# Expert products in plain fp32 on column tiles, in place of hi/lo splits

## What was changed

The splits go. Each slot's weights are used as they land, in plain fp32, and the ring has 16 buffers, three of them where `Wh` lay. Of a slot, the 64 sample columns stand as stationary tile twice: two blocks of 512 weight columns go side by side, one to partitions 0 to 63 and one to 64 to 127 of a PSUM bank. The 16 prompt columns, padded with zeros to 32, stand four times, for four blocks. So a slot has four products on 64-column tiles and four on 32-column tiles. SiLU and product work on the sample as 128 x 512 and on the prompt as 64 x 512. In the down product the prompt's even and odd row blocks are summed apart, and ScalarE (`odd_half`) and VectorE (`y_prompt_rows`) add the two halves. For the last expert this stands after the sample's part.

The diff, cut to its core (most removed lines are left out, since the functions before stand above):

```diff
-NSLOT, NWH = 13, 4
+NSLOT, N_LOW = 16, 13
...
-LEAD = 3
-X_AT, H_AT = (1, 4), (2, 3)
+X_AT, H_AT = 3, 2
...
+GATE_B, UP_B, GU_P_B, HT_B, XT_B = 0, 1, 3, 2, (6, 7)
+SLQ = 96
+PR = 48
+def dn_banks(e):
+    return (4, 5) if e < NE - 1 else (0, 1)
...
+    wr = [at(f"wr{s}", [P, 2048], Dz + 8192 * s if s < N_LOW else Bz + 8192 * (s - N_LOW)) for s in range(NSLOT)]
+    assert 8192 * N_LOW <= 65536 + 40960
...
+    XB = 4 * KC * SLQ
+    XT = [at(f"XT{b}", [P, KC, SLQ], Fz + 8192 + b * XB) for b in range(2)]
+    HT = [at(f"HT{b}", [P, KC, SLQ], Fz + 8192 + (2 + b) * XB) for b in range(2)]
+    y_odd, y_sum = at("y_odd", [SL, D], Fz + 20480), at("y_sum", [SL, D], Fz + 24576)
...
+    assert XF_SLOT + 3 <= N_LOW
...
+    yh = [at("yh0", [SL, D], Bz + 24576, F32R), at("yh1", [SL, D], Dz + 8192 * XF_SLOT + 20480, F32R)]
+    yl = [at("yl0", [SL, D], Bz + 28672, F32R), at("yl1", [SL, D], Fz + 28672, F32R)]
...
+    gate_s, gate_p = at("gate_s", [P, H2], Cz + 12288), at("gate_p", [64, H2], Cz + 14336)
+    h_s, h_p = at("h_s", [P, H2], Cz + 16384), at("h_p", [64, H2], Cz + 18432)
...
             s = n % NSLOT
             if n == N_HOLD:
                 sp.wait_ge(gathered[0], 16)
+            if n == N_LOW:
+                sp.wait_ge(mod_used, 6 * KC)
             if n >= NSLOT:
                 sp.wait_ge(W_used, n - NSLOT + 1)
             if kind == "gu":
...
-        for n in range(W_POOL):
-            pool.wait_ge(W_hi, n + 1)
-            pool.tensor_tensor(Wl[n][:], wr[n][:], Wh[n][:].bitcast(F32), ALU.subtract).then_inc(W_lo, 1)
+        pool.wait_ge(lg_ps, CH)
+        for buf in (XT[0], XT[1], HT[0], HT[1]):
+            pool.memset(buf[:, :, SL:SLQ], 0.0).then_inc(zeroed, 1)
...
+        def x_copy(e):
+            act.wait_ge(x_t, 2 * e + 1)
+            act.activation(XT[e % 2][:, 0:4, 0:SL], x_bank(0).rearrange("p (k s) -> p k s", k=4), ACT.Copy).then_inc(xT_s[0], 1)
...
             if e == 0:
                 act.wait_ge(acc_out, 16 * CH)
             else:
...
+                act.wait_ge(gu_ok, 2 * e - 1)
+            act.activation(gate_s[:], bank(GATE_B), ACT.Silu).then_inc(act_ok, 1)
+            if e:
+                act.wait_ge(gu_ok, 2 * e)
+            act.activation(gate_p[:], bank(GU_P_B, rows=64), ACT.Silu).then_inc(act_ok, 1)
+        def hT_copy(e):
+            act.wait_ge(ht_ps, 2 * e + 1)
+            act.activation(HT[e % 2][:, :, 0:CAP_S].rearrange("p (a b) s -> p b a s", a=2),
+                           bank(HT_B).rearrange("p (b a s) -> p b a s", b=4, a=2), ACT.Copy).then_inc(hTs_ok, 1)
+        def odd_half(e):
+            act.wait_ge(W_used, DN_END[e] + 1)
+            if e:
+                act.wait_ge(y_ok, e)
+            b = dn_banks(e)[1]
+            for a in range(2):
+                act.activation(y_odd[CAP_S:SL, H2 * a:H2 * a + H2], PS[64 + 32 * a:64 + 32 * a + CAP_P, 512 * b:512 * b + 512],
+                               ACT.Copy, scale=g_slot[CAP_S:SL, e:e + 1]).then_inc(odd_ok, 1)
         act.activation(table_scr[:, 0:1], epsc[:], ACT.Silu)
...
+        act.wait_ge(zeroed, 6)
+        x_copy(0)
+        for n in range(len(ORDER)):
             for e in range(NE):
...
+                if n == GU_END[e]:
                     silu_gate(e)
...
+                if e + 1 < NE and n == GU0[e] + X_AT:
+                    x_copy(e + 1)
+                if n == GU_END[e] + H_AT:
+                    hT_copy(e)
+                if n == DN_END[e] and e < NE - 1:
+                    odd_half(e)
         act.activation(table_scr[:, 0:1], epsc[:], ACT.Sqrt)
         steps = [0]
...
+        act.wait_ge(W_used, len(ORDER) - 4)
+        act.activation(yh[0][0:CAP_S, :], ysc[0][0:CAP_S, :], ACT.Copy).then_inc(yh_ok, 1)
...
+            act.activation(yh[1][0:CAP_S, H2 * h:H2 * h + H2], ysc[1][0:CAP_S, H2 * h:H2 * h + H2], ACT.Copy).then_inc(yh_ok, 1)
+        odd_half(NE - 1)
+        act.wait_ge(y_ok, NE + 2)
+        act.activation(yh[1][CAP_S:SL, :], ysc[1][CAP_S:SL, :], ACT.Copy).then_inc(yh_ok, 1)
...
         last.then_inc(top_t, 1)
...
+        def x_transposes(e):
+            pe.wait_ge(gathered[e % 2], 16 * (e // 2 + 1))
+            for h in range(2):
+                if e:
+                    pe.wait_ge(xT_s[h], e)
+                else:
+                    pe.wait_ge(slot_ok, 2)
+                if h and e >= 2:
+                    pe.wait_ge(hTp_ok, e - 1)
+                for m in range(4):
+                    last = pe.transpose(x_bank(h)[:, m * SL:(m + 1) * SL], Xg[e % 2][:, (4 * h + m) * P:(4 * h + m + 1) * P],
+                                        ident[0:SL, 0:SL])
+                last.then_inc(x_t, 1)
+        def h_transposes(e):
+            pe.wait_ge(gu_ok, 2 * e + 1)
             if e:
...
+                pe.wait_ge(hTs_ok, e)
             else:
...
+                pe.wait_ge(mod_row, 4)
             for m in range(4):
...
+                last = pe.transpose(bank(HT_B, m * P, (m + 1) * P), h_s[:, m * P:(m + 1) * P], ident)
+            last.then_inc(ht_ps, 1)
+            pe.wait_ge(gu_ok, 2 * e + 2)
+            pe.wait_ge(xT_s[1], min(e + 2, NE))
+            if e:
+                pe.wait_ge(hTp_ok, e)
             for m in range(4):
...
+                last = pe.transpose(bank(XT_B[1], 4 * SL + m * PR, 4 * SL + (m + 1) * PR), h_p[0:PR, m * P:(m + 1) * P],
+                                    ident[0:PR, 0:PR])
             last.then_inc(ht_ps, 1)
         mod_group(5, U_G, range(5, KC))
         warm_top(2)
...
+        x_transposes(0)
+        pe.wait_ge(zeroed, 6)
         for n, (kind, e, k) in enumerate(ORDER):
...
+            s = n % NSLOT
+            w = wr[s]
+            pe.wait_ge(w_in_slot[s], 16 * (n // NSLOT + 1))
             if kind == "gu":
                 if k % 4 == 0:
...
+                    pe.wait_ge(xT_s[k // 4], e + 1)
+                if k == 0 and e:
+                    pe.wait_ge(gu_ok, 2 * e)
+                x = XT[e % 2][:, k, :]
+                for b, lo in ((GATE_B, 0), (UP_B, 1024)):
+                    for j in range(2):
+                        pe.matmul(PS[64 * j:64 * j + 64, 512 * b:512 * b + 512], x[:, 0:CAP_S],
+                                  w[:, lo + 512 * j:lo + 512 * j + 512], start=(k == 0), stop=(k == KC - 1))
+                for j in range(4):
+                    last = pe.matmul(PS[32 * j:32 * j + 32, 512 * GU_P_B:512 * GU_P_B + 512], x[:, CAP_S:SLQ],
+                                     w[:, 512 * j:512 * j + 512], start=(k == 0), stop=(k == KC - 1))
             else:
...
+                bs, bp = dn_banks(e)
+                if k == 0:
+                    pe.wait_ge(hTs_ok, e + 1)
+                    pe.wait_ge(hTp_ok, e + 1)
+                    if e and e < NE - 1:
+                        pe.wait_ge(y_ok, e)
+                for f in (2 * k, 2 * k + 1):
+                    lo = 1024 * (f % 2)
+                    for j in range(2):
+                        pe.matmul(PS[64 * j:64 * j + 64, 512 * bs:512 * bs + 512], HT[e % 2][:, f, 0:CAP_S],
+                                  w[:, lo + 512 * j:lo + 512 * j + 512], start=(f == 0), stop=(f == KC - 1))
+                for j in range(4):
+                    f, lo = 2 * k + j // 2, 1024 * (j // 2) + 512 * (j % 2)
+                    last = pe.matmul(PS[32 * j:32 * j + 32, 512 * bp:512 * bp + 512], HT[e % 2][:, f, CAP_S:SLQ],
+                                     w[:, lo:lo + 512], start=(k == 0), stop=(k == KC // 2 - 1))
             last.then_inc(W_used, 1)
...
+            if kind == "gu" and e + 1 < NE and k == X_AT:
+                x_transposes(e + 1)
+            for e_ in range(NE):
+                if n == GU_END[e_] + H_AT:
+                    h_transposes(e_)
         pe.wait_ge(y_ok, NE - 1)
         pe.wait_ge(hot_ok, 2)
         for c in range(CH):
             pe.wait_ge(acc_in[c], 16)
             if c == PC:
                 pe.wait_ge(z_ok, 1)
+            if FIN_BANK[c] == dn_banks(NE - 1)[0]:
+                pe.wait_ge(y_ok, NE + 2)
             out = [bank(FIN_BANK[c] + h) for h in range(2)]
             for h in range(2):
                 pe.matmul(out[h], ident, xf[:, c, 512 * h:512 * h + 512], start=True, stop=False)
+            rs = slice(0, CAP_S) if c < PC else slice(CAP_S, SL)
             if c == 0:
                 pe.wait_ge(yl_ok, 1)
                 for h in range(2):
...
+                    pe.matmul(out[h], hot[0][rs, :], yh[0][rs, 512 * h:512 * h + 512], start=False, stop=False)
+                    pe.matmul(out[h], hot[0][rs, :], yl[0][rs, 512 * h:512 * h + 512], start=False, stop=False)
+            if c == PC:
+                pe.wait_ge(yl_ok, 4)
             for h in range(2):
...
+                if c < PC:
+                    pe.wait_ge(yl_ok, 2 + h)
+                pe.matmul(out[h], hot[1][rs, c * P:(c + 1) * P], yh[1][rs, 512 * h:512 * h + 512], start=False, stop=False)
+                pe.matmul(out[h], hot[1][rs, c * P:(c + 1) * P], yl[1][rs, 512 * h:512 * h + 512],
```

(221 more changed lines are left out.)

## The computation

```python
def expert_choice_ffn(h, w_router, w_gate_up, w_down):
    B, N, D = h.shape
    cap = CAP_FACTOR * N // N_EXPERTS          # 64 for the sample, 16 for the prompt
    aff = jax.nn.softmax((h @ w_router).astype(jnp.float32), axis=-1)
    g, idx = lax.top_k(jnp.swapaxes(aff, 1, 2), cap)
    xs = jax.vmap(lambda hb, ib: hb[ib])(h, idx)
    gu = jnp.einsum('becd,edf->becf', xs, w_gate_up)       # w_gate_up: 16 x 1024 x 2048
    gate, up = jnp.split(gu, 2, axis=-1)
    y = jnp.einsum('becf,efd->becd', jax.nn.silu(gate) * up, w_down) * g[..., None].astype(h.dtype)
    return jax.vmap(lambda ib, yb: jnp.zeros((N, D), yb.dtype).at[ib.reshape(-1)].add(yb.reshape(-1, D)))(idx, y)
```

## Where the time went without the edit

| | |
|---|---|
| time, median of three | 929.23 us (927.48 to 930.04) |
| span of the profiled execution | 926.3 us |
| granted TensorE clock, mean | 0.987 of full |
| TensorE busy | 880.6 us, 95% |
| VectorE busy | 775.7 us, 84%, of it 432.6 us for the low parts of the weights (L1927) |
| ScalarE busy | 583.5 us, 63%, of it 367.4 us for the high parts (L912) |
| DMA | 272.80 MB, mean 294 GB/s |
| expert products, busy | gate and up 606.9 us in 1536, down 302.2 us in 768 |
| expert transposes, busy | L1375 14.5 us, L1388 14.1 us |

### One profiled run, no edit

The page is one execution under the profiler, slowest core; times in us unless marked ns, Lnnn a source line. Parts: engine busy times, 40 slices in busy tenths (PEclk is TensorE's granted clock), DMA queues, the critical chain, the costliest instruction groups (busy, mean ns, idle before and its releaser), DMA issues.

```text
span 926.3 us, 12681 instructions
## 1 busy us (share of the span) xinstructions
PE 880.6 (95%) x5127; PEld 625.9 (68%) x5127; DVE 775.7 (84%) x828; ACT 583.5 (63%) x606; POOL 159.5 (17%) x109
## 2 busy tenths in 40 slices
PE   6989999698899979999999999999999999999995
PEld 5779977466688865666666666666666666666663
DVE  4579654889789877898998998898998998898877
ACT  2365376756622236777777777777777777777752
POOL 0000300010011052002312311321320320320220
PEclk9999999999999988999999999999999999999998
DMA  9920540450086479999999999999999999999717
GB/s 338 389 92 6 206 183 1 183 183 2 4 319 255 185 317 363 379 416 389 402 403 389 388 412 391 388 415 385 385 416 381 377 414 381 382 401 391 253 14 204
DMA packets 59349, 272.80 MB, mean 294 GB/s; under 512 B 6728, under 2 KB 7036, under 8 KB 42908
## 3 DMA queue, kind: packets, MB, share of 16 engines
q1 hardware_dynamic: 50848, 245.33, 67.3%
q0 software_dynamic: 7536, 24.00, 9.2%
q10 hardware_dynamic: 908, 2.68, 0.8%
HBM read 257.99 MB, written 14.00 MB: 294 GB/s over the span
## 4 chain that ended last, share of the span: by engine, by line
PE 81%; DVE 8%; ACT 5%; DMA 3%; issue 2%; SPq 1%; ACTq 0%; DVEq 0%
PE PS L998 23%; PE PS L999 23%; PE PS L1000 23%; PE PS L1213 2%; PE PS L1197 2%; DMA w_qkv<-in_w_in 2%; PE PS L1236 1%; PE PS L1375 1%; PE PS L1388 1%; PE PS L1167 1%; DMA acc_scratch<-ysc,idx_u 1%; ACT WX L726 1%; ACT xnT L669 1%; PE PS L1021 1%; PE PS L1289 1%
## 5 line engine op out<-in xcount | busy, mean ns | idle before, releaser
L1927 DVE TENSOR_TENSOR Wl<-wr,Wh 128x2048 fp32r<-128x2048 f32 x190 | 432.6, 2290 | 52.2 <-ACT Wh L912 52.1
L912 ACT ACTIVATE Wh<-wr 128x2048 fp32r<-128x2048 f32 x192 | 367.4, 1915 | 69.6 <-PE PS L1000 69.5
L998 PE MATMUL PS<-Wh,Xh 128*80 128x512 f32 x512 | 203.3, 397 | 1.3 <-ACT gate_act L934 0.8
L1000 PE MATMUL PS<-Wl,Xh 128*80 128x512 f32 x512 | 201.9, 394 | 0.0
L999 PE MATMUL PS<-Wh,Xl 128*80 128x512 f32 x512 | 201.7, 394 | 0.0
L564 POOL DMA_INDIRECT acc_scratch<-ysc,idx_u x15 | 81.2, 5412 | 418.5 <-DVE ysc L1958 418.5
L1000 PEld LDWEIGHTS PS<-Wl,Xh 128*80 128x80 f32 x512 | 76.1, 149 | 42.5 <-issue 0.7
L998 PEld LDWEIGHTS PS<-Wh,Xh 128*80 128x80 f32 x512 | 76.2, 149 | 42.1 <-issue 1.9
L999 PEld LDWEIGHTS PS<-Wh,Xl 128*80 128x80 f32 x512 | 76.2, 149 | 39.7 <-issue 0.7
L998 PE MATMUL PS<-Wh,HTh 128*80 128x512 f32 x256 | 101.6, 397 | 0.0
L999 PE MATMUL PS<-Wh,HTl 128*80 128x512 f32 x256 | 100.4, 392 | 0.0
(11 more groups left out here) (314 smaller groups left out, 1226.3 us busy)
## 6 DMA issues: line engine op xcount, KB each, us to landing
wr<-in_w_gate_up SPq DMA_DIRECT2D x128, 1024.0 KB, 12.2
wr<-in_w_down SPq DMA_DIRECT2D x64, 1024.0 KB, 11.0
ring<-in_w_mod SPq DMA_DIRECT2D x24, 1024.0 KB, 10.2
ring<-in_w_in SPq DMA_DIRECT2D x4, 1024.0 KB, 11.4
ring<-in_w_out SPq DMA_DIRECT2D x4, 1024.0 KB, 6.6
w_qkv<-in_w_in SPq DMA_DIRECT2D x4, 768.0 KB, 14.1
h_scratch<-h POOLq DMA_DIRECT2D x5, 512.0 KB, 5.5
acc_scratch<-xt POOLq DMA_DIRECT2D x5, 512.0 KB, 5.9
```

The costliest lines, as they stand in the source:

```text
L912: act.activation(Wh[n % NWH][:], wr[s][:], ACT.Copy).then_inc(W_hi, 1)
L998: pe.matmul(out, w[0], x[0], start=first, stop=False)
L1000: return pe.matmul(out, w[0], x[1], start=False, stop=last)
L1927: dve.tensor_tensor(Wl[s][:], wr[s][:], Wh[n % NWH][:].bitcast(F32), ALU.subtract).then_inc(W_lo, 1)
```

## Forecast, written ahead of the run

TensorE was taken to bound the expert phase: 2.77 us a slot, 532 us in all, 19 us less. With about 2 and 4 us given back and 1 us gained, net 14 us less: 915 us, range 898 to 934 us.

## Measured

The kernel now needs 3.5% more time.

The changed kernel takes 961.65 us (959.43 to 962.25) where the kernel before takes 929.63 us in the same comparison: a ratio of 1.0346, with a 95% interval of 1.0323 to 1.0369. It is 3.5% slower. The profiled execution's span is 959.8 us, 33.5 us more than before.

A forecast was written before the change was run, and what follows sets the result against it.

The forecast's parts named there:

- three tile rounds of a slot: Expert products on TensorE: two 64-column pairs and one 32-column round of four, estimated 0.88 us each, 2.64 us a slot.
- price per round: Expert products, scaled from overlapping groups to 512 columns: at most 0.92 us a pair and 1.0 a round, estimated 0.88 each.
- strongest way to slower: Changing between 64- and 32-column tiles drains TensorE: 0.15 us lost on three rounds, 3.2 us a slot, about 995 us; slower 0.17.
- hi/lo splits: Weight splitting on ScalarE and VectorE in the expert phase: both wait for TensorE, so removing it gives nothing by itself.
- Column tiles: Expert products on TensorE: tiles overlap, 0.23 us a 64-column pair of 128 columns, at most 0.50 a 32-column round of 256.
- Transposes: TensorE in the expert phase: stay about as they are, at most 0.15 us a slot, taken as 0.13.
- Expert 1: Near the start of the expert phase: expert 1 now waits for the first SiLU and product, about 2 us given back.
- work behind the last expert product: End of the expert phase: prompt halves to be added, scaled and split, 0.7 us each pass, partly hidden, about 4 us.
- splits at the start: Start of the expert phase: the first weight splits go, 1 us gained.
- weight stream: Weight transfers by DMA in the expert phase: about 2.6 us a slot, 2.7 with gathers and scatters, just under TensorE's 2.77.

## Review

### Why the prediction was wrong

**What was predicted.** 915 us, 14 us faster. The measured time is 961.65 us against 929.63, a ratio of 1.0346: 3.5% slower.

**The main cause.** TensorE loses about 0.14 us each time it goes from 64-column tiles to 32-column tiles or back, and the changed kernel does that twice in each of its 192 weight slots. With the order of the two widths turned round in every second slot, which leaves one change per slot but at transposes, the kernel took 940.15 us; with none inside or between slots, by running the sample columns as two 32-column tiles, it took 911.41 us. The expert phase, from the first expert product to the first of the final layer, is 578.0 us in the changed kernel, 557.9 us with one change (2.6 us of it lost to a lower granted clock) and 527.2 us with none: 50.8 us less for 352 changes taken out, 0.144 us each. The Trainium skill, TensorEngine Tiling (Array Packing), section Key Properties, says that "Changing tiling mode (not just tile) drains the TensorE". The traces agree that a change costs time: steps of one width start 0.43 us apart, and a change adds about 0.14 us. That it is the emptying of the engine that costs it, no run here shows.

**The step that failed.** The prediction put 0.88 us to each of the three tile rounds of a slot (two of them on 64 columns, one on 32), 2.64 us in all; measured is 2.86 us, 0.95 a round. Its price per round came from groups of products that all had one tile width, and for those it was right: in one width a round takes 0.86 us, and the kernel on 32-column tiles alone takes 2.57 us a slot. The sum had no term for going from one width to the other, which put that loss at nothing with no row to show it; it is 0.29 us a slot, some 55 us in all. Against it stand 13 us by which the rounds alone were priced too high (2.64 against 2.57 us a slot). The prediction did name it as its strongest way to slower, with 0.15 us lost on each of three rounds and 995 us (its own terms make about 1001). That a change costs time, and how much, was right there; there are two changes a slot and not three.

**The steps that held.** The hi/lo splits were off the path: VectorE's busy time fell by 390.5 us and ScalarE's by 347.1 us, with no gain, since in the kernel before ScalarE's pass over the weights had waited 69.5 us for TensorE, and VectorE's 52.1 us for ScalarE. Column tiles did overlap, two at a time on 64 columns and four on 32. Transposes were put at 0.13 us a slot: those of an expert's tokens take 0.70 us (15 times in the phase) and those of its hidden rows 0.96 us (16 times), 25.9 us in all, or 0.13. Expert 1 waited 2.3 us for its first SiLU and product (2 us were said). The work behind the last expert product grew by 3.9 us (4 were said): the passes that add, scale and split the prompt rows take 5.1 us there (934.07 to 939.16) before the first statistics of the final layer. The 1 us that the splits at the start were to give back is 0.6 us: from the first transpose of expert 0's tokens to the first expert product it is 1.18 us in place of 1.80, and the kernel before ran there at the lower clock.

**The sum, put right.** 192 slots of 2.86 us, 25.9 us of transposes and 2.3 us of waits are 577 us, against a measured phase of 578.0 us; before it was 550.9 us. The 27.1 us between the two phases and the 3.9 us at the end are 31 us, against a measured 32.0 us.

**A bound that was not reached.** The prediction took the weight stream to need 2.7 us a slot. With 32-column tiles alone a slot takes 2.57 us, but 2.75 with transposes and the wait at expert 1 (527.2 / 192), which is just above that bound. TensorE waited for no weights, with the DMA engines full at 399 GB/s. So no run shows the bound to be wrong, and none was held up by it.

**What stays open.** Whether the 0.14 us are the emptying of the array or the weight loads, which do not run ahead over a change, was not taken apart: the trace shows both together, about 0.10 us on the last step of the old width and 0.02 to 0.05 us on the first of the new. How much faster than 2.75 us a slot the weights could come is open too.

### What to carry to other kernels

Count the changes of tile width per unit of work, and price each from a trace as the step across it less the step within a width: here 0.14 us, where a step is 0.43 us. Where widths mix, cut the wider operand into tiles of the narrower width (which cost no more here, even with half as many loads again) or put products of one width side by side. A price per product that was read from groups of one width holds only inside such a group.

### What the runs showed that was not expected

Weight loads run one step ahead of their products within a width, and not over a change: ahead of it none is recorded for 0.81 to 0.84 us. Two 32-column tiles that read the same weight columns cost no more than one 64-column tile: four of the first and two of the second both make a step of 0.43 us. A slot of twelve 32-column products takes 2.57 us, and one of four on 64 columns and four on 32 takes 2.86 us; the 0.29 us between them are the two changes of width.
